# Modulating the first hidden activations in two channel halves, with both query weight pieces loaded between the halves' modulation weights

### What is the reference?

```python
def decoder_layer(x, c, mix_fn, ada_w_l, ada_b_l, ln1_pre_l, ...):
    mod = (c @ ada_w_l + ada_b_l)[:, None, :]              # c (1 or 8, 1024), ada_w_l (1024, 6144)
    sh1, sc1, g1, sh2, sc2, g2 = jnp.split(mod, 6, axis=-1)
    h = rms_norm(x, ln1_pre_l) * (1 + sc1) + sh1           # 512 + 64 tokens of 1024 channels
    mixed, new_state = mix_fn(h @ w_in_l)                  # u, q, k, v, qi (512 columns), ki, wi
    x = x + g1 * rms_norm(mixed @ w_out_l, ln1_post_l)
    h = rms_norm(x, ln2_pre_l) * (1 + sc2) + sh2
    f = jnp.square(jax.nn.relu(h @ w_ff1_l)) @ w_ff2_l
    return x + g2 * rms_norm(f, ln2_post_l), new_state
```

### What does the change do?

The eight channel chunks are handled in two halves. The pieces of the first four chunks (`ada` 0, 1, 4, 5) come first, then both `qi` pieces, then the pieces of the last four (`ada` 2, 3, 6, 7); x is loaded ahead of them all. The modulation is turned and scaled in two halves (`turned_half`), ScalarE and VectorE prepare four chunks at a time, and TensorE runs `qi` 0 and then `qi` 1 over the first four chunks, with the modulation of the second half and the turning of chunks between, and then both over the last four. PSUM banks are dealt out anew, so that four query outputs stay open at once, and the three filler products before the first projection (`keep_busy(2, 3)`) are gone.

```diff
+EARLY_SLOT = (0, 1, 2, 3, 0, 1, 2, 3, 2, 3)
...
-    p = [("ada", i) for i in range(8)]
-    p += [("qi", 0), ("qi", 1), ("kiwi", 0), ("k", 0), ("k", 1), ("q", 0), ("u", 0)]
+    p = [("ada", 0), ("ada", 1), ("ada", 4), ("ada", 5), ("qi", 0), ("qi", 1)]
+    p += [("ada", 2), ("ada", 3), ("ada", 6), ("ada", 7)]
+    p += [("kiwi", 0), ("k", 0), ("k", 1), ("q", 0), ("u", 0)]
...
+def two_on(kind, i):
+    return SPLIT[NTH[AT[(kind, i)]] + 2] + 1
...
-    take("rowsT", 4)
-    for i in range(1, 8, 2):
-        take(("ada", i), i // 2 % 2)
-    take(("modT", 0), 3)
+    take("rowsT", 7)
+    take(("ada", 1), 0), take(("ada", 5), 1), take(("ada", 3), 2), take(("ada", 7), 2)
+    take(("modT", 0, 0), 3), take(("modT", 0, 1), 3)
     for kc in range(KC):
-        take(("hT", 0, kc), 4 + kc % 4)
+        take(("hT", 0, kc), 4 + kc % 2)
     take(("hTS", 0), 3)
     for i in range(2):
-        take(("qi", 2 * i), 0), take(("qi", 2 * i + 1), 1), take(("qiR", i), 2), take(("qiS", i), 2)
+        take(("qi", 2 * i), 6 * i), take(("qi", 2 * i + 1), 6 * i + 1), take(("qiR", i), 2), take(("qiS", i), 2)
...
-    return n % EARLY if n < 8 else n % NRAW
+    return EARLY_SLOT[n] if n < len(EARLY_SLOT) else n % NRAW
...
-            for n in range(2):
-                load_piece(n)
             sp.dma_start(x_in[:, 0:NT, :], xp).then_inc(S["x_landed"], 16)
             sp.dma_start(x_in[0:TS, NT, :], xs).then_inc(S["x_landed"], 16)
-            for n in range(2, AT[("k", 0)]):
+            for n in range(AT[("k", 0)]):
...
-            for i in range(4):
-                modulation(i)
-            out = claim(("modT", 0))
-            turned_quarter(out, 0)
-            modulation(4)
-            turned_quarter(out, 1)
-            modulation(5)
+            modulation(0)
+            modulation(1)
             pe.wait_ge(S["small_in"], 96)
             done(turn(claim("rowsT")[:, 0:52], rows_in[:, :], 52), "rowsT")
-            modulation(6)
-            turned_quarter(out, 2)
-            modulation(7)
+            modulation(4)
+            modulation(5)
+            out = claim(("modT", 0, 0))
+            turned_quarter(out, 0)
             pe.wait_ge(S["normed"], NT + 1)
-            for kc in range(2):
-                turned_chunk(0, x_nrm, kc)
-            done(turned_quarter(out, 3), ("modT", 0))
-            for kc in range(2, 4):
-                turned_chunk(0, x_nrm, kc)
+            turned_chunk(0, x_nrm, 0)
+            done(turned_quarter(out, 2), ("modT", 0, 0))
+            turned_chunk(0, x_nrm, 1)
             def keep_busy(bank, n):
                 for _ in range(n):
                     mm(psum[bank][:, :], cc("ident"), cst[:, 0:512], True, True)
-            keep_busy(2, 3)
-            hidden_ready = []
-            def first_pair(kind, i, hi, lo):
-                k = hidden_ready.pop()
-                outs = [claim((kind, 2 * i + j)) for j in range(2)]
-                for kc in range(KC):
-                    pe.wait_ge(S["h_hi"], k * KC + kc + 1)
-                    pe.wait_ge(S["h_low"], k * KC + kc + 1)
-                    for j in range(2):
-                        cols = slice(128 * j, 128 * j + 128)
-                        mm(outs[j][:, :], hi[:, kc, cols], act_hi[:, kc, :], kc == 0, False)
-                        mm(outs[j][:, :], hi[:, kc, cols], act_lo[:, kc, :], False, False)
-                        last = mm(outs[j][:, :], lo[:, kc, cols], act_hi[:, kc, :], False, kc == KC - 1)
-                        if kc == KC - 1:
-                            done(last, (kind, 2 * i + j))
-                    if kc < 4:
-                        turned_chunk(0, x_nrm, kc + 4)
-                    elif kc == 4:
-                        turned_rows(0, x_nrm)
+            def rows_chunk(outs, hi, lo, kc):
+                pe.wait_ge(S["h_hi"], kc + 1)
+                pe.wait_ge(S["h_low"], kc + 1)
+                for j in range(2):
+                    cols = slice(128 * j, 128 * j + 128)
+                    mm(outs[j][:, :], hi[:, kc, cols], act_hi[:, kc, :], kc == 0, False)
+                    mm(outs[j][:, :], hi[:, kc, cols], act_lo[:, kc, :], False, False)
+                    yield mm(outs[j][:, :], lo[:, kc, cols], act_hi[:, kc, :], False, kc == KC - 1)
...
-                if hidden_ready:
-                    first_pair(kind, i, hi, lo)
-                else:
-                    for j in range(2):
-                        k = (kind, 2 * i + j)
-                        done(chunk_p(claim(k)[:, :], hi, lo, slice(128 * j, 128 * j + 128)), k)
-                        if j == 0:
-                            fold_pending()
-                            between()
-                if i == 0 and kind == "qi":
-                    pe.wait_ge(S["hs_lo"], 1)
+                for j in range(2):
+                    k = (kind, 2 * i + j)
+                    done(chunk_p(claim(k)[:, :], hi, lo, slice(128 * j, 128 * j + 128)), k)
+                    if j == 0:
+                        fold_pending()
+                        between()
                 done(rows_s(claim((kind + "R", i))[:, :], both), (kind + "R", i))
...
-            hidden_ready.append(0)
-            for i in range(2):
-                project("qi", i)
+            def index_queries():
+                hi0, lo0, both0 = piece("qi", 0)
+                outs0 = [claim(("qi", j)) for j in range(2)]
+                for kc in range(4):
+                    list(rows_chunk(outs0, hi0, lo0, kc))
+                    if kc < 2:
+                        turned_chunk(0, x_nrm, kc + 2)
+                hi1, lo1, both1 = piece("qi", 1)
+                outs1 = [claim(("qi", 2 + j)) for j in range(2)]
+                out = claim(("modT", 0, 1))
+                for kc in range(4):
+                    list(rows_chunk(outs1, hi1, lo1, kc))
+                    if kc == 0:
+                        modulation(2)
+                    elif kc == 1:
+                        modulation(3)
+                        turned_chunk(0, x_nrm, 4)
+                    elif kc == 2:
+                        turned_quarter(out, 1)
+                        modulation(6)
+                        turned_chunk(0, x_nrm, 5)
+                    else:
+                        modulation(7)
+                        done(turned_quarter(out, 3), ("modT", 0, 1))
+                for kc in range(4, KC):
+                    for j, last in enumerate(rows_chunk(outs0, hi0, lo0, kc)):
+                        if kc == KC - 1:
+                            done(last, ("qi", j))
+                    if kc < 6:
+                        turned_chunk(0, x_nrm, kc + 2)
+                    elif kc == 6:
+                        turned_rows(0, x_nrm)
+                for kc in range(4, KC):
+                    for j, last in enumerate(rows_chunk(outs1, hi1, lo1, kc)):
+                        if kc == KC - 1:
+                            done(last, ("qi", 2 + j))
+                    if kc == 5:
+                        pe.wait_ge(S["hs_lo"], 1)
+                        done(rows_s(claim(("qiR", 0))[:, :], both0), ("qiR", 0))
+                        pending.append(("qi", 0))
+                    elif kc == 6:
+                        fold_pending()
+                done(rows_s(claim(("qiR", 1))[:, :], both1), ("qiR", 1))
+                pending.append(("qi", 1))
+            index_queries()
...
-                act.wait_ge(S["mod_ok"], 2 * (k + 1))
+            def turned_hidden(k, chunks=range(KC)):
+                act.wait_ge(S["mod_ok"], 2 * (k + 1) if k or chunks[-1] >= 4 else 1)
...
-            modulation(1)
             act.wait_ge(S["x_landed"], 32)
             for t in range(NT + 1):
                 square((0, t), x_in[0:rows_of(t), t, :], sum_of(0, t))
             for t in range(NT + 1):
                 root(0, t)
+            modulation(1)
+            free(run(rows_t[:, :], full(act, "rowsT")[:, 0:52]), "rowsT")
+            modulation(5)
+            hi_until(AT[("qi", 0)] + 1)
+            turned_hidden(0, range(4))
+            hi_until(AT[("qi", 1)] + 1)
             modulation(3)
-            modulation(5)
-            free(run(rows_t[:, :], full(act, "rowsT")[:, 0:52]), "rowsT")
-            hi_until(AT[("qi", 0)] + 1)
             modulation(7)
-            turned_hidden(0)
-            hi_until(AT[("qi", 1)] + 1)
+            turned_hidden(0, range(4, KC))
             def pair_rows(kind, i):
                 free(run(halves, full(act, (kind + "R", i))[:, :]), (kind + "R", i))
-                hi_until(AT[(kind, i)] + 3)
+                hi_until(two_on(kind, i))
...
+            def turned_half(x):
+                out = full(dve, ("modT", 0, x))
                 evacuated(dve, "rowsT")
-                bias = rows_t[:, 20 + 16 * k:36 + 16 * k].unsqueeze(2).to_broadcast([128, 16, 9])
-                free(nc.vector.tensor_tensor(m, out[:, 0:144].rearrange("p (j m) -> p j m", m=9), bias, ALU.add), ("modT", k))
-                evacuated(dve, ("modT", k))
```

(42 more changed lines are left out.)

### What does the profiler show before the change?

How to read it: one execution, slowest core, us unless ns; L and a number is a source line. 1 busy time by engine, 2 the same in 40 slices (tenths; PEclk the granted TensorE clock), 3 DMA queues, 4 the chain that set the end, 5 groups by cost and what they waited for, 6 DMA issues and landing times.

```text
span 868.7 us, 12640 instructions
## 1 busy us (share of the span) xinstructions
PE 808.6 (93%) x4870; PEld 652.2 (75%) x4870; DVE 442.2 (51%) x824; ACT 325.4 (37%) x628; POOL 84.4 (10%) x143
## 2 busy tenths in 40 slices
PE   2999999889988999799989999999999999999987
PEld 0477657678854566567869988999889998899875
DVE  0352584999967985334656421343334443244255
ACT  1472552224266664323564422333113331133231
POOL 2042300101623421000000000000000000000000
PEclk9999999989999999899999999999999999999999
DMA  9934310211368888935112222213321221221303
GB/s 309 326 82 137 107 49 1 61 48 61 105 206 264 270 295 295 332 132 172 49 49 98 81 70 93 97 49 98 97 93 54 98 85 62 96 97 50 97 0 110
DMA packets 68783, 105.92 MB, mean 122 GB/s; under 512 B 6986, under 2 KB 32214, under 8 KB 68714
## 3 DMA queue, kind: packets, MB, share of 16 engines
q1 hardware_dynamic: 64194, 96.48, 33.4%
q0 software_dynamic: 3296, 6.39, 2.5%
q10 hardware_dynamic: 1232, 2.23, 0.7%
HBM read 100.04 MB, written 5.15 MB: 121 GB/s over the span
## 4 chain that ended last, share of the span: by engine, by line
PE 81%; DVE 7%; DMA 5%; ACT 3%; issue 3%; SPq 1%; POOL 0%; DVEq 0%; ACTq 0%
PE bank L779 77%; PE bank L782 3%; DMA pages<-in_ada_w 2%; DVE score L1956 1%; DMA pages<-in_cache_k 1%; DVE small L1952 1%; ACT w_split L1376 1%; DMA raw<-in_w_in 1%; ACT stage L1401 1%; SPq L584 1%; DMA raw<-in_ada_w 1%; DVE keys L1809 0%; DVE probs L2049 0%; DVE probs L2037 0%; DVE act_lo L1809 0%
## 5 line engine op out<-in xcount | busy, mean ns | idle before, releaser
L779 PE MATMUL bank<-tok_hi,w_split 128*128 128x288 f32 x1024 | 206.0, 295 | 4.2 <-DVE tok_lo L1809 3.6
L779 PEld LDWEIGHTS bank<-tok_hi,w_split 128*128 128x128 f32 x1024 | 164.5, 188 | 5.5 <-ACT tok_hi L1401 2.7
L509 DVE TENSOR_TENSOR w_split<-raw,w_split 128x2048 fp32r<-128x2048 f32 (+2 forms) x47 | 106.2, 2259 | 118.1 <-ACT w_split L1376 117.9
L779 PE MATMUL bank<-w_split,hid_hi 128*128 128x512 f32 x512 | 158.7, 391 | 0.0
L779 PE MATMUL bank<-tok_lo,w_split 128*128 128x288 f32 x512 | 150.8, 294 | 0.0
L1376 ACT ACTIVATE w_split<-raw 128x2048 fp32r<-128x2048 f32 (+2 forms) x48 | 89.4, 1863 | 89.3 <-PE bank L779 85.5
L779 PEld LDWEIGHTS bank<-w_split,hid_hi 128*128 128x128 f32 x512 | 95.9, 188 | 20.9
L779 PE MATMUL bank<-act_hi,w_split 128*128 128x512 f32 (+1 forms) x288 | 100.7, 410 | 6.5 <-DVE q_lo L1812 5.4
L779 PE MATMUL bank<-w_split,hid_lo 128*128 128x512 f32 x256 | 100.3, 392 | 0.0
L779 PEld LDWEIGHTS bank<-tok_lo,w_split 128*128 128x128 f32 x512 | 96.0, 188 | 0.1
L1401 ACT ACTIVATE stage<-bank 128x288 f32<-128x288 f32 (+3 forms) x83 | 36.8, 446 | 117.2 <-PE bank L779 108.6
(11 more groups left out here) (259 smaller groups left out, 1085.4 us busy)
## 6 DMA issues: line engine op xcount, KB each, us to landing
raw<-in_w_ff SPq DMA_DIRECT2D x32, 1024.0 KB, 5.4
raw<-in_ada_w SPq DMA_DIRECT2D x20, 1024.0 KB, 5.2
raw<-in_w_in SPq DMA_DIRECT2D x10, 1024.0 KB, 6.8
pages<-in_cache_k SPq DMA_DIRECT2D x24, 256.0 KB, 5.4
v_pages<-in_cache_v SPq DMA_DIRECT2D x24, 256.0 KB, 5.8
pages<-in_ada_w SPq DMA_DIRECT2D x4, 1024.0 KB, 12.9
raw<-in_w_out SPq DMA_DIRECT2D x4, 1024.0 KB, 7.9
x_in<-in_x_prompt SPq DMA_DIRECT2D x1, 2048.0 KB, 14.8
```

Of the source, the lines that this page charges most:

```text
L509: return ops.tensor_tensor(lo, r, hi.bitcast(F32), ALU.subtract)
L779: return nc.tensor.matmul(out, lhsT, rhs, start=start, stop=stop, skip_group_check=True)
```

### What were the times without the change?

| | us |
|---|---|
| median of three runs | 871.48 |
| profiled execution, its own time | 870.35 |
| its span in the trace | 868.7 |
| TensorE (PE) busy | 808.6 (93%) |
| weight loads of TensorE (PEld) busy | 652.2 (75%) |
| VectorE (DVE) busy | 442.2 (51%) |
| ScalarE (ACT) busy | 325.4 (37%) |

### What happened to the run time?

Slower: a run takes 0.78% more time than it did.

With the change the kernel takes 878.84 us, the median of five runs (878.39 to 881.24), against 871.48 us (867.88 to 872.95) for the five runs of the kernel before: a ratio of 1.0078, 95% interval 1.0056 to 1.0101. The profiled execution took 881.24 us with a span of 879.6 us, and is the longest of the five; the granted clock over its span was 0.977, against 0.985 in the profile before.

The account below looks back on a forecast made before the run. Loads were taken to bound the kernel up to 45.8 us, then TensorE. An earlier start, given back in a serial chain, ends the stage near 79.3 instead of 76.2, 3 us more: 874.3 us, range 869.5 to 878.5.

Parts of the forecast that it names:

- Landing of the pieces: Loads before the projections: fourth modulation piece in at about 24.7 us, the two query weight pieces at about 27.5 and 30.3.
- The start near 32 us: First projection product: starts near 32 us, not at 45.8, as scaling overlaps the split of the weights.
- 1.4 us for a chunk: TensorE's projection products: each chunk was taken to cost 1.4 us, eight chunks in the second half 11.2 us.
- the 2.74 us of filler products: Before the first projection: the removed filler products were counted as 2.74 us gone from TensorE's work.
- paced by ScalarE: First query piece, first half: its four chunks follow ScalarE's pace and end near 39 us.
- The second query piece near 41.4 us: Second query weights, first half: split only behind the first four chunks, so their products start near 41.4 us.
- 1.94 us for a modulation: TensorE's modulation pieces between the halves: each was taken to cost 1.94 us.
- The serial chain through the loads: Modulation pieces 6 and 7 wait for buffers, arrive near 50.4 and 53.5 us; second half starts at about 61.2.
- The end: End of the index queries: 18.1 us of TensorE work from 61.2 us, ending near 79.3 instead of 76.2.
- The rival, that a later wait absorbs the shift: Behind the stage: a later wait, at longest 4.8 us for `q_lo`, absorbs the shift, giving 871 us; no separate chance.

### Why the prediction had the direction and too small a size

The prediction was 874.3 us, 3 us over the kernel before, with a range of 869.5 to 878.5 us and the odds on a change within 0.5% (0.65, against 0.28 for slower); measured were 878.84 us, 0.3 us above that range, and a ratio of 1.0078. The main cause of the outcome is that the start of the projections moved ahead by 11.1 us (from 45.81 to 34.69 us), while the stage from there to the end of the index queries grew by 18.0 us (30.35 to 48.31 us), so that it ends 6.84 us later. The 18.0 us are three things:

- About 8.2 us is work that TensorE used to do while it waited for loads, and now does between the products: four modulation pieces, two turned quarters, and more turning of chunks (busy time at full clock 37.6 us against 29.4).
- 5.5 us is new waiting of TensorE (6.42 us against 0.93). The second half's modulation stands in TensorE's program behind the first chunks of the second query weights, which ScalarE and VectorE split last. With nothing but those modulations moved ahead, into gaps of TensorE, the stage shrank by 5.9 us and the kernel took 870.98 us, 0.9975 of the kernel before (0.9943 to 1.0008).
- 4.3 us is TensorE's clock at half rate behind the two longest waits (2.63 and 2.92 us), where products started 0.43 us apart and not 0.23. With nothing but filler products in these waits the stage shrank by 4.0 us and the kernel took 873.58 us, 1.0003 of the kernel before (0.9975 to 1.0031).

Point by point:

- Landing of the pieces: the prediction had the fourth modulation piece at 24.7 us and the first query weights at 27.5; the trace shows 24.91, and the split starting at 27.91. Right.
- The start near 32 us: it was 34.69. The forecast had the modulation ready ahead of the weights. But the turning of two quarters of the modulation (1.88 and 1.72 us) and of the chunks between them ran at the slow rate; the modulation was ready at 31.6 us, 1.8 us after ScalarE's split of the weights, and VectorE takes up their low part only behind it.
- "1.4 us for a chunk", a price read at full rate in the kernel before, is the term that failed most. The first two chunks behind the first wait took 2.7 and 2.6 us, and the two behind the last wait 2.1 and 2.0 us. The prediction named the 2.74 us of filler products that were taken out as something saved; in the kernel before they lay in a wait, and with them alone left out its stage took 2.6 us more, and TensorE ran at a granted clock of 0.50 for the first 5.5 us of that stage.
- The first four chunks "paced by ScalarE": they were paced by TensorE. ScalarE stood 4.06 and 1.37 us until TensorE had turned the third and the fourth chunk, which stand in TensorE's program behind the slow products of the first and the second.
- The second query piece near 41.4 us: it was 46.91, for these three reasons. The order was right: four chunks, then ScalarE's split, then VectorE's.
- 1.94 us for a modulation was too much: that is its price at the slow rate. In the middle of fast products it took 1.06 us, which for four pieces took 3.5 us of the miss back.
- The serial chain through the loads: as forecast, the second half's last two modulation pieces were issued only when TensorE had read those before them, and the first of them landed in 5.3 us. But TensorE had work until then and waited 0.05 us for it, and in a second profile of the changed kernel the chain of waits runs through TensorE's own work there. What held the second half was TensorE's own order, and the copying, turning, scaling and splitting behind it, which took 4.7 us (forecast 4.8). Two additions of the forecast are slightly off: buffers read at 44.7 and 48.0 us and 5.2 us to landing make 49.9 and 53.2, not 50.4 and 53.5, and 871.48 plus the 3.1 us by which the stage was to end later makes 874.6, not 874.3. Neither explains the miss.
- The end: the second half began at 63.71 us instead of 61.2, and the stage ended at 83.0 instead of 79.3. This miss of 3.7 us is what is left of larger ones that partly cancel: the second query piece was 5.5 us late, the stretch from there to the second half was 3.0 us shorter than forecast, and the second half 1.2 us longer. That the total came so near is in part luck.
- The rival, that a later wait absorbs the shift, didn't come about: VectorE's `q_lo` holds TensorE 4.8 us at the longest in both traces, and the window of 124 us behind the stage has 116.5 us of TensorE's work in both.

The Trainium skill, page "TensorE: Matmul & The Clock Gate", Part 1 on the clock gate, gives the engine two rates, 1.2 and 2.4 GHz, set by how busy it has been. This case's traces agree: products of 512 columns started 0.43 us apart behind the waits and 0.23 us apart otherwise, and the granted clock was 0.50, the lower level, for 5.5 us behind the wait left open in the kernel before by leaving out its fillers.

What stays open: with the second query piece loaded behind two of the second half's modulation pieces, and nothing else altered, the kernel took 877.49 us, 1.0047 (1.0022 to 1.0073), with the waits of the changed kernel; whether the load order has a small share of its own is not settled by these times. The 8.2 us of moved work is counted from the traces; no run took it back.

### What carries over to other kernels?

An early start is worth only what is left after the work that had been hidden in the old wait, the new waits, and the products behind those: add up all three for the stage before calling the start a gain. Where TensorE waits some microseconds in front of dense products, read what the next products cost, not the length of the wait alone; filler products in idle time may be worth keeping, as the 2.6 us of the stage here show. In a program that runs in order, put whatever frees a buffer or starts a long chain into the gap in front of the work that it will hold up.

### What did the runs show of the hardware?

Between 34.7 and 40.4 us of the changed kernel the profile's granted clock reads 1.00 while products start 0.43 us apart; from 64.5 to 67.7 us, with products the same 0.43 us apart, it reads 0.50. Here the pace of the products was the surer sign. The Trainium skill, page "TensorE: Matmul & The Clock Gate", Part 1, under "Seeing it yourself", calls the trace's events of the clock gate unreliable; the 1.00 over products 0.43 us apart agrees.

The recorded 1.00 over the first 76 us of the kernel before has to be read with the same care. Its modulation at 24.74 us took 1.94 us and its turned quarter at 26.61 us 1.88 us, where the changed kernel took 1.06 and 0.95 us for them among fast products. In the changed kernel, too, TensorE was at the slow pace before the wait of 2.63 us began, so the fillers put into that wait had to bring the pace up and not only to hold it; the products behind them were fast.

How soon full rate came back differed between executions of the same work: in the two profiles of the changed kernel the pace turned near 40.5 and near 39.2 us, 5.8 and 5.0 us behind the first product. The ends of the queries, 83.00 and 82.20 us, differ mostly by the start (34.69 and 34.16 us), and by 0.27 us in the length of the stage.
